# GpSimd splits the first down weight, and the output leaves in five parts instead of four

## The edit

The low half of the first down weight ("d", 0) moves from VectorE to GpSimd. In GpSimd's list it stands behind the first multiplication of the residual rows; the bounds of that list are now named by down units. The stores of the output are taken from `OUT_PARTS`: the last half row is computed and stored in two parts of 256 columns.

```diff
+OUT_PARTS = [(0, 0, HALF), (0, HALF, D), (1, 0, HALF), (1, HALF, HALF + HALF // 2), (1, HALF + HALF // 2, D)]
...
 def low_on_vector(u):
     kind, i = ORDER[u]
-    return (kind == "d" and i < NF - LATE) or (kind in ("o", "g") and i % 2 == 1) or (kind, i) == ("ug", 0)
+    return (kind == "d" and 1 <= i < NF - LATE) or (kind in ("o", "g") and i % 2 == 1) or (kind, i) == ("ug", 0)
...
-            for b, half in ((0, 0), (0, 1), (1, 0), (1, 1)):
-                sp.wait_ge(y_ve, 2 * b + half + 1)
-                sp.dma_start(out[b, :, half * HALF:(half + 1) * HALF],
-                             y[:, b, half * HALF:(half + 1) * HALF]).then_inc(stored, 16)
-            sp.wait_ge(stored, 16 * 2 * TB)
+            for i, (b, first, end) in enumerate(OUT_PARTS):
+                sp.wait_ge(y_ve, i + 1)
+                sp.dma_start(out[b, :, first:end], y[:, b, first:end]).then_inc(stored, 16)
+            sp.wait_ge(stored, 16 * len(OUT_PARTS))
...
-                if f <= NF - LATE - 1:
+                if 1 <= f < NF - LATE:
                     low("d", f)
...
-            def ln2_out(b, half):
-                o, s = bank[rows_bank(b, half)][:, :], slice(half * HALF, (half + 1) * HALF)
+            def ln2_out(b, first, end):
+                half, o = first // HALF, first % HALF
                 ve.wait_ge(ln2_rstd, b + 1)
-                ve.scalar_tensor_tensor(y[:, b, s], o, rstd[:, b, :], b2_b[:, s], ALU.mult, ALU.add).then_inc(y_ve, 1)
+                ve.scalar_tensor_tensor(y[:, b, first:end], bank[rows_bank(b, half)][:, o:o + end - first], rstd[:, b, :],
+                                        b2_b[:, first:end], ALU.mult, ALU.add).then_inc(y_ve, 1)
...
-                for half in range(2):
-                    ln2_out(b, half)
+                for row, first, end in OUT_PARTS:
+                    if row == b:
+                        ln2_out(b, first, end)
...
             gp.wait_ge(rows1_ok, 1)
-            lows(UNIT["ug", 0], UNIT["ug", 2])
+            lows(UNIT["ug", 0], UNIT["d", 0])
             for b in range(TB):
                 gp.wait_ge(zn_act if b else zn_ve, len(ZN_PARTS))
                 gp.tensor_tensor(y[:, b, :], zn[:, b, :], g1_b[:, :], ALU.mult)
-                lows(UNIT["ug", 2 + 2 * b], UNIT["ug", 3 + 2 * b])
+                lows(UNIT["d", 2 * b], UNIT["d", 2 * b + 1])
                 gp.drain()
                 gp.tensor_tensor(y[:, b, :], y[:, b, :], b1_b[:, :], ALU.add).then_inc(resid, 1)
-                lows(UNIT["ug", 3 + 2 * b], UNIT["ug", 4 + 2 * b])
-            lows(UNIT["ug", 2 + 2 * TB], len(ORDER))
+                lows(UNIT["d", 2 * b + 1], UNIT["d", 2 * b + 2])
+            lows(UNIT["d", 2 * TB], len(ORDER))
```

## The computation

```python
x = layer_norm(ALPHA * x + sliding_window_attention(x, ...), ln1_g, ln1_b)    # 2048 x 1024
ple = (p @ ple_w) * sigmoid(x @ ple_gate_w + ple_gate_b)
h = causal_depthwise_conv(x @ ffn_w_up, conv_w, conv_b)                       # 1024 -> 2 * 2816, width 3
g, u = split(h, 2)
ffn = (gelu(g) * u) @ ffn_w_down                                              # 2816 -> 1024
x = layer_norm(ALPHA * x + ffn + ple, ln2_g, ln2_b)
```

## Baseline

| what | value |
|---|---|
| time, median of 3 runs | 331.19 us (329.25 to 353.83) |
| the profiled execution | 329.62 us, its span 327.7 us |
| span of the cores | 325.9 to 327.8 us |
| TensorE matmul busy | 314.8 us (96%) |
| VectorE / ScalarE / GpSimd busy | 215.8 (66%) / 181.6 (55%) / 190.6 (58%) us |
| chain that ended last | 85% TensorE |
| HBM read, written | 54.13 MB, 1.05 MB |

### Profiler output for the unedited kernel

How to read it: one execution, slowest core, us unless ns; L and a number is a source line. 1 busy time by engine, 2 the same in 40 slices (tenths; PEclk the granted TensorE clock), 3 DMA queues, 4 the chain that set the end, 5 groups by cost and what they waited for, 6 DMA issues and landing times.

```text
span 327.7 us, 5930 instructions; the slowest of 8 cores (325.9 to 327.8 us)
## 1 busy us (share of the span) xinstructions
PE 314.8 (96%) x2245; PEld 288.0 (88%) x2245; DVE 215.8 (66%) x398; ACT 181.6 (55%) x344; POOL 190.6 (58%) x99
## 2 busy tenths in 40 slices
PE   8799999989999999989999999999999999999991
PEld 8798888868999788979999999999999999999981
DVE  2557567657996746476555597688679669644465
ACT  4557886888531635885555555555555555557400
POOL 1006455333962351979997777776666666698800
PEclk9899999999999999999999999999999999999997
DMA  6999721303669096729656665666666677682003
GB/s 170 291 328 281 232 66 64 125 5 115 208 161 285 4 223 235 226 97 230 208 192 193 189 182 171 186 171 178 178 182 180 190 191 195 192 229 93 0 2 128
DMA packets 17052, 55.57 MB, mean 170 GB/s; under 512 B 2288, under 2 KB 3200, under 8 KB 17024
## 3 DMA queue, kind: packets, MB, share of 16 engines
q1 hardware_dynamic: 17024, 55.19, 57.4%
HBM read 54.13 MB, written 1.05 MB: 168 GB/s over the span
## 4 chain that ended last, share of the span: by engine, by line
PE 85%; ACT 4%; DVE 4%; DMA 2%; issue 2%; POOL 1%; SPq 1%; DVEq 1%; ACTq 0%
PE bank L324 26%; PE bank L325 25%; PE bank L326 25%; DMA raw<-w_first 2%; PE bank L381 2%; PE bank L403 2%; PE bank L419 2%; ACT prob L695 1%; DVE w3l L872 1%; POOL w5l L1188 1%; PE bank L538 1%; PE bank L502 1%; PE bank L427 1%; PE bank L519 1%; DVE prob L898 1%
## 5 line engine op out<-in xcount | busy, mean ns | idle before, releaser
L838 ACT ACTIVATE tap<-bank,cols 128x256 f32<-128x256 f32 x44 | 24.9, 565 | 67.8 <-PE bank L326 67.8
L1188 POOL TENSOR_TENSOR w5l<-raw,w5h 128x1024 fp32r<-128x1024 f32 x13 | 39.4, 3027 | 25.7 <-ACT w5h L674 25.6
L1125 DVE SCALAR_TENSOR_TENSOR tap<-bank,cols,tap 128x256 f32<-128x256 f32 x44 | 21.2, 482 | 44.5 <-ACT tap L838 44.0
L1188 POOL TENSOR_TENSOR w1l<-raw,w1h 128x1024 fp32r<-128x1024 f32 x13 | 33.2, 2553 | 25.7 <-ACT w1h L674 25.7
L1188 POOL TENSOR_TENSOR w4l<-raw,w4h 128x1024 fp32r<-128x1024 f32 x13 | 33.2, 2551 | 19.9 <-ACT w4h L674 19.9
L1188 POOL TENSOR_TENSOR w2l<-raw,w2h 128x1024 fp32r<-128x1024 f32 x14 | 41.0, 2926 | 4.1 <-ACT w2h L674 4.1
L324 PE MATMUL bank<-x1h,w5h 128*128 128x258 f32 x88 | 24.9, 283 | 0.0
L325 PE MATMUL bank<-x1l,w5h 128*128 128x258 f32 x88 | 24.8, 282 | 0.0
L872 DVE TENSOR_TENSOR w3l<-raw,w3h 128x1024 fp32r<-128x1024 f32 x10 | 24.8, 2480 | 0.0
L326 PE MATMUL bank<-x1h,w5l 128*128 128x258 f32 x88 | 24.7, 280 | 0.0
L1127 DVE SCALAR_TENSOR_TENSOR bank<-bank,cols,tap 128x256 f32<-128x256 f32 x44 | 21.7, 493 | 3.3
(11 more groups left out here) (337 smaller groups left out, 1090.1 us busy)
## 6 DMA issues: line engine op xcount, KB each, us to landing
raw<-w_up SPq DMA_DIRECT2D x44, 512.0 KB, 5.3
raw<-w_down SPq DMA_DIRECT2D x22, 512.0 KB, 3.7
raw<-w_o SPq DMA_DIRECT2D x8, 512.0 KB, 3.3
raw<-w_gate SPq DMA_DIRECT2D x8, 512.0 KB, 5.6
raw<-w_q SPq DMA_DIRECT2D x6, 512.0 KB, 9.9
raw<-w_first SPq DMA_DIRECT2D x3, 384.0 KB, 8.4
raw<-w_ple SPq DMA_DIRECT2D x2, 512.0 KB, 3.9
g_b<-ln_g SPq DMA_DIRECT2D x2, 512.0 KB, 6.4
```

What stands on the lines that cost most here:

```text
L838: sc.activation(tap[a][:, :], up_bank(kind, f)[:, HALO:NQ], ACT.Identity, scale=cols[:, c + 2:c + 3], bias=cols[:, c + 3:c + 4]).then_inc( ...
L1125: ve.scalar_tensor_tensor(tap[a][:, :], src[:, 1:1 + TOK], cols[:, c + 1:c + 2], tap[a][:, :], ALU.mult, ALU.add)
L1188: gp.tensor_tensor(w[1][:, :], raw[u % RAW][:, :], f32(w[0][:, :]), ALU.subtract).then_inc(w_lo_gp, 1)
```

## Forecast, written ahead of the run

TensorE was taken to bound the kernel, busy for 96% of the span. The gap's 1.1 us and the tail's about 0 summed to 1.1 us earlier: from about 330.4 to 329.3 us, 8 times in 10 between 327.6 and 331.4.

## Timing with the edit

The edit hardly moved the run time (-0.41%).

| what | before | after |
|---|---|---|
| median of 20 runs each | 329.71 us (329.13 to 353.83) | 328.58 us (327.69 to 363.0) |
| ratio to before | | 0.9959, 95% interval 0.9946 to 0.9972 |
| span of the cores, profiled | 325.9 to 327.8 us | 324.8 to 327.6 us |

The account below looks back on a forecast made before the run.

Parts of the forecast that it names:

- TensorE's idle gap of 1.13 us: Ahead of the first down unit, TensorE idles until VectorE's residual of the down weight ends; the whole 1.13 us goes.
- GpSimd's hole of 2.04 us: GpSimd's idle time after the multiplication filling y; a 2.4 us subtraction fits mostly inside, delaying the next by about 0.4 us.
- The feared case: In GpSimd's full queue, 141.5 to 172 us, the inserted 2.4 us delays a weight TensorE needs: 332.0 us.
- VectorE's relief: After the first feature block, VectorE is 2.9 us lighter and does the second block's taps sooner.
- the tail: Behind TensorE's last matmul: an extra pass and store, the last store 128 KB; about 0, from -0.3 to +0.3 us.
- its base, 330.4 us: Starting time for the whole kernel, taken between the median and the profiled run's 329.62 us.

## Review

### Why the prediction was right

**The main cause.** TensorE no longer waits for the low half of the first down weight; the wait was 1.1 us on each of the 8 cores and is on none. From VectorE's first tap pass (its first step of the convolution) to the first matmul with that weight the cores take 7.75 us where they took 9.04 us, and the stage behind it, to the last statistics of the second layer norm, 176.95 us where it took 177.06 us: 1.40 us together. With the new place of the subtraction alone, and the stores as before, both stages are 7.76 and 176.95 us and the kernel takes 0.9929 of before (0.9905 to 0.9952). With the two-part store alone they are 9.05 and 177.06 us and the ratio is 0.9994 (0.9976 to 1.0011).

**That TensorE's idle gap of 1.13 us ahead of that matmul would go whole** was right in its mechanism, and a little small in its size: 1.40 us. Of the difference, 0.16 us is in how the gap was read: the profile counts it from the modelled end of a matmul, 0.28 us after its start, while matmuls here start 0.12 us apart. Another 0.11 us is the first matmul after the wait, 0.50 us before and 0.40 us after, with the second one 0.34 us and 0.23 us behind it. With the 1.13 us these are the whole 1.40 us.

**That the subtraction would fit into GpSimd's hole of 2.04 us**, and delay the next one by 0.4 us harmlessly, was right: the subtraction follows the multiplication at once, the next one begins 4.73 us after the multiplication's start where it began after 4.47 us, no new wait of TensorE appears behind it, and GpSimd waits for its inputs again about 30 us later, as before. The feared case, a late weight on some core that costs 1.3 us, occurred on none; its price had been added up wrongly, as 332.0 us, where 330.4 + 1.3 is 331.7 us.

**That VectorE's relief would help its next block** was true in time: the second feature block's first convolution pass begins 7.13 us after the first block's, where it began after 8.92 us. No gain of it is to be seen, since the wait accounts for the whole 1.40 us (as shown above). When VectorE kept the work, but did it between the two pairs of convolution passes of the first block, the ratio was 0.9944 (0.9920 to 0.9968) with the same two stages. What counts is when the low half is there, not who makes it. Two things made it late on VectorE. It stood behind the whole of the first block, and so began only at 142.11 us; and it began while GpSimd ran a subtraction of its own and ended 1.08 us after that, in 2.92 us instead of the 1.22 us which it takes alone. The prediction took the 2.92 us as they stood and did not see the collision. Begun at 142.11 us it would alone have ended near 143.3 us, ahead of TensorE, which would have been there at about 143.8 us (0.12 us behind its last matmul of 143.68 us); that this collision by itself made the gap is worked out so, and was not tried by itself.

**That the tail would stay, within 0.3 us,** held on six of the eight cores, as a small loss: from the last statistics to the end it is 5.87 us in the median where it was 5.75 us. That is VectorE's extra pass (1.53 us for three passes, 1.41 us for two); the store of 128 KB lands in 2.1 us, as one of 256 KB does. On the other two, and on four of eight with the two-part store alone, the tail was 0.6 to 0.8 us longer; there the unsplit stores landed late as well, in 2.7 to 2.8 us. In the profiles of the three kernels with four stores, 24 cores, none landed later than 2.4 us in the median, so the split is under suspicion; that it is the reason is not shown.

**The sum.** 1.40 - 0.12 = 1.28 us, beside 1.35 us (0.92 to 1.78) by the ratio and 1.13 us by the medians; forecast was 1.1 us. It came so near with some luck: the gap was put 0.27 us too small and the tail, put at nothing, took 0.12 us back. The forecast time, 329.3 us, lies 0.7 us above the measured 328.58 us because its base, 330.4 us, came from few runs and lay that much above the median of 20, 329.71 us.

### What to carry to other kernels

On a path that one engine bounds, list that engine's waits and remove the one that another engine's order of work makes; which engine does the work matters less than when it is done, and a hole in an otherwise full list can take it. Read VectorE's and GpSimd's rows of one stretch together: here the same subtraction on two SBUF inputs cost 1.2 us or 2.9 us, depending on what the other engine ran. A last store cut in half brings nothing while, as here, the smaller one takes as long to land (2.1 us) and the cut costs an extra pass.

### What the runs showed of the hardware that was not expected

A start 0.06 us later was enough for GpSimd to be held for nearly the whole of VectorE's subtraction: its multiplication took 3.44 us instead of 2.40 us when it began at 136.91 us, behind VectorE's subtraction of 136.85 to 138.07 us. On the eight cores of that run it took 3.41 to 3.45 us.

The wait of TensorE cost more than the idle time on its row says: 1.40 us for a row of 1.13 us.

The cores of one profiled run reach the feed-forward stage up to 3.8 us apart with the same program, and the two stages behind it, up to the last statistics, are equal to 0.02 us, so stage lengths show a change of a tenth of a microsecond that the spans and the times cannot.
